# Expert weights in two transfers of 2 MB, and result blocks stored from the scalar engine with four buffers

**Profiler page.** How to read it: one execution, slowest core, us unless ns; L and a number is a source line. 1 busy time by engine, 2 the same in 40 slices (tenths; PEclk the granted TensorE clock), 3 DMA queues, 4 the chain that set the end, 5 groups by cost and what they waited for, 6 DMA issues and landing times. The chain is left out here.

```text
span 1827.5 us, 33887 instructions
## 1 busy us (share of the span) xinstructions
PE 1324.5 (72%) x13500; PEld 843.2 (46%) x13501; DVE 608.0 (33%) x1528; ACT 402.1 (22%) x755; POOL 108.1 (6%) x132
## 2 busy tenths in 40 slices
PE   4899998796866666598977498976685655565554
PEld 2577876574433333354544376745442332333232
DVE  1778418744210111111111877088410100010002
ACT  2311114412211111122212413153121111111111
POOL 1000000000000000000002004100000000000001
PEclk8899999897988889899989699998797877777776
DMA  9575216315899999998862644352479999999992
GB/s 360 191 281 189 98 54 259 124 64 231 347 417 422 419 419 420 375 374 318 333 276 65 247 164 140 137 230 95 185 321 420 419 419 423 417 422 418 421 399 83
DMA packets 108311, 520.72 MB, mean 285 GB/s; under 512 B 16693, under 2 KB 17070, under 8 KB 99806
## 3 DMA queue, kind: packets, MB, share of 16 engines
q1 hardware_dynamic: 94338, 502.77, 68.5%
q0 software_dynamic: 13712, 17.11, 2.9%
q10 hardware_dynamic: 204, 0.07, 0.0%
HBM read 499.74 MB, written 20.06 MB: 284 GB/s over the span
## 5 line engine op out<-in xcount | busy, mean ns | idle before, releaser
L1239 PE MATMUL bank<-arena 128*32 128x256 f32 x5184 | 347.3, 427 | 119.2 <-DMA arena<-in_e_w_gu_dram 102.4
L1239 PEld LDWEIGHTS bank<-arena 128*32 128x32 f32 x5184 | 186.1, 124 | 280.0 <-DMA arena<-in_e_w_gu_dram 112.0
L1293 DVE TENSOR_TENSOR arena<-arena,bank 128x128 f32<-128x128 f32 x81 | 23.4, 288 | 776.0 <-ACT arena L1312 776.0
L249 PE MATMUL bank<-place_r 128*128 128x512 f32 x512 | 206.8, 404 | 15.0 <-DVE place_r L244 10.7
L250 PE MATMUL bank<-place_r 128*128 128x512 f32 x512 | 202.6, 396 | 0.0
L251 PE MATMUL bank<-place_r 128*128 128x512 f32 x512 | 202.0, 395 | 0.0
L1251 PE MATMUL bank<-arena 128*32 128x256 f32 x2592 | 199.2, 459 | 3.1 <-issue 2.3
L1317 ACT ACTIVATE arena<-bank 128x256 f32 x81 | 31.0, 383 | 614.3 <-DMA ys<-arena 539.4
L1244 PE MATMUL bank<-ident,arena 128*128 128x128 f32 x81 | 30.6, 377 | 171.4 <-DVE arena L1293 171.4
L1222 PE MATMUL bank<-S,arena 128*32 128x256 f32 x2096 | 131.0, 385 | 11.0 <-DVE arena L1278 11.0
L1251 PEld LDWEIGHTS bank<-arena 128*32 128x32 f32 x2592 | 92.2, 129 | 83.6 <-issue 52.7
(11 more groups left out here) (259 smaller groups left out, 1251.0 us busy)
## 6 DMA issues: line engine op xcount, KB each, us to landing
arena<-in_e_w_gu_dram SPq DMA_DIRECT2D x62, 4096.0 KB, 20.4
arena<-in_e_w_dn_dram SPq DMA_DIRECT2D x64, 2048.0 KB, 18.2
arena<-in_ada_w_dram SPq DMA_DIRECT2D x24, 2048.0 KB, 7.9
arena<-in_m_w_in_dram SPq DMA_DIRECT2D x8, 2048.0 KB, 8.5
arena<-in_d_w_in_dram SPq DMA_DIRECT2D x6, 2048.0 KB, 8.2
ys<-arena POOLq DMA_DIRECT2D x81, 128.0 KB, 14.3
ys<-S SPq DMA_DIRECT2D x1, 8192.0 KB, 33.6
arena<-in_e_w_gu_dram SPq DMA_DIRECT2D x4, 2048.0 KB, 12.5
```

The lines of the kernel that those rows point to most:

```text
L249: pe.matmul(to, lh, rl, start=start, stop=False)
L1239: last = pe.matmul(bank[1][32 * q:32 * q + 32, 0:256], lhs, w[:, :, q * P:(q + 1) * P], start=(k == 0), stop=(k == KT - 1), skip_group_che ...
```

**Timings so far.**

| | before |
|---|---|
| median of 3 runs | 1827.14 us |
| the profiled execution, its own time | 1829.21 us |
| its span in the trace | 1827.5 us |
| TensorE matmul busy | 1324.5 us (72%) |
| ScalarE busy | 402.1 us (22%) |
| moved by DMA | 520.72 MB, mean 285 GB/s |
| expert stage of layer 0, first gate-and-up matmul | at 448.9 us |
| last gate-and-up matmul of layer 1 | at 1796.8 us |

**Task.**

```python
def expert_block(args):
    t_blk, e = args
    xb = xt[t_blk]
    g_, u_ = jnp.split(xb @ w_gu[e], 2, axis=-1)
    return (jax.nn.silu(g_) * u_) @ w_dn[e]

y = lax.map(expert_block, (tok_buf.reshape(nblk, MOE_BLOCK), blk_e))
y = y.reshape(cap, -1) * gate_buf[:, None].astype(y.dtype)
return jax.ops.segment_sum(y, tok_buf, num_segments=n_tok)
```

**Modification.** Every gate-and-up load becomes two transfers of 2 MB (before, only two of the 64 were split), each with a semaphore of its own, and TensorE waits for the second half only when it comes to it, at k = 4. The result buffers become four. GpSimd's part is gone. ScalarE issues the store of block t-1 on its own queue in block t, after block t's silu and after the copy of the gathered rows; the store still waits until all earlier stores have landed. The copy into `yb` keeps its wait, counted for four buffers.

```diff
--- before.py
+++ after.py
@@ -192,7 +192,7 @@
     slot_key = sb("slot_key", [P, 2, TILES])
 
     ys = nc.dram_tensor("ys", (YROWS, D), F32, kind="Internal").ap()
-    tabd = nc.dram_tensor("tabd", (2, 2 * NE + 1), I32, kind="Internal").ap()
+    tabd = nc.dram_tensor("tabd", (4, 2 * NE + 1), I32, kind="Internal").ap()
 
     G = S2[:, :, 0:D]
     MASK_ROW = MASK[:].rearrange("p a b -> p (a b)")[:, 0:D]
@@ -207,7 +207,7 @@
     multiplied = {}
 
 
-    gu_loaded = [sem(f"gu_loaded{s}") for s in range(3)]
+    gu_loaded = [[sem(f"gu_loaded{s}_{half}") for half in range(2)] for s in range(3)]
     dn_loaded = [sem(f"dn_loaded{s}") for s in range(3)]
     rw_loaded, gates_loaded = sem("rw_loaded"), sem("gates_loaded")
 
@@ -1142,18 +1142,14 @@
     N_OF = [len(range(s, NE, 3)) for s in range(3)]
 
 
-    GATE_UP, LOW, HIGH = slice(0, KT), slice(0, KT // 2), slice(KT // 2, KT)
-    IN_HALVES = {(0, 1), (1, 2)}
-
-
-    def gate_up_landed(layer, s, i):
-
-        halves = sum((earlier, s) in IN_HALVES for earlier in range(layer + 1))
-        return (i + layer * N_OF[s] + 1 + halves) * 16
-
-    def load_gate_up(eng, layer, e, s, ks=GATE_UP):
+    LOW, HIGH = 0, 1
+
+
+    def load_gate_up(eng, layer, e, s, halves=(LOW, HIGH)):
         src = e_w_gu[layer].rearrange("e (p k) n -> p e k n", p=P)
-        eng.dma_start(gu_w[s][:, ks, :].unsqueeze(1), src[:, bass.ds(e, 1), ks, :]).then_inc(gu_loaded[s], 16)
+        for half in halves:
+            ks = slice(half * KT // 2, (half + 1) * KT // 2)
+            eng.dma_start(gu_w[s][:, ks, :].unsqueeze(1), src[:, bass.ds(e, 1), ks, :]).then_inc(gu_loaded[s][half], 16)
 
     def load_down(eng, layer, e, s):
         src = e_w_dn[layer].rearrange("e (k p) n -> p e k n", p=P)
@@ -1162,12 +1158,12 @@
     @phase
     def experts(layer, tiles):
         nt = len(tiles)
-        a0 = PLACE["x"]
+        a0, YB = PLACE["x"], 4
         xg, xT = region(a0, 256), region(a0 + 256, 256)
         sg, av, aT = (region(a0 + 512 + i * P, P) for i in range(3))
-        yb = region(a0 + 1024, 2 * 256)
-        both = region(a0 + 1536, 2, nt * B)
-        pick = region(a0 + 2048, nt, B)
+        yb = region(a0 + 1024, YB * 256)
+        both = region(a0 + 1024 + YB * 256, 2, nt * B)
+        pick = region(a0 + 1280 + YB * 256, nt, B)
         key = slot_key[:, :, 0:nt]
         rows = [S1[:, 0, :], S1[:, 1, :], G[:, 0, :], G[:, 1, :]]
         picked, gath, xg_c, xt_t, xt_c, gu_mm, si_, a_, at_t, at_c, dn_mm, yc, yst, oh, kd = (sem(f"moe{layer}_{n}") for n in (
@@ -1194,23 +1190,14 @@
                     sp.wait_ge(dn_mm, t0 + nb)
                     load_down(sp, layer, e, s)
 
+                for row in range(YB):
+                    sp.dma_start(tabd[row:row + 1, :], tab[0:1, :]).then_inc(yst, 16)
+                    sp.wait_ge(yst, 16 * (row + 1))
                 with sp.Fori(1, NE // 3) as i:
                     for s in range(3):
                         refill(i * 3 + s, s, i)
                 for s in range(NE % 3):
                     refill(NE // 3 * 3 + s, s, NE // 3)
-
-            @block.gpsimd
-            def _(pool):
-                for row in range(2):
-                    pool.dma_start(tabd[row:row + 1, :], tab[0:1, :]).then_inc(yst, 16)
-                    pool.wait_ge(yst, 16 * (row + 1))
-                n = total(pool)
-                with pool.Fori(0, n) as t:
-                    pool.wait_ge(yc, t + 2)
-                    pool.wait_ge(yst, (t + 2) * 16)
-                    pool.dma_start(quarters(ys, t), yb[:, bass.ds((t % 2) * 256, 256)]).then_inc(yst, 16)
-                pool.wait_ge(yst, (n + 2) * 16)
 
             @block.tensor
             def _(pe):
@@ -1231,8 +1218,9 @@
 
                 def one_block(t, s, i):
                     pe.wait_ge(xt_c, t + 1)
-                    pe.wait_ge(gu_loaded[s], gate_up_landed(layer, s, i))
                     for k in range(KT):
+                        if k % (KT // 2) == 0:
+                            pe.wait_ge(gu_loaded[s][2 * k // KT], (i + layer * N_OF[s] + 1) * 16)
                         w = gu_w[s][:, k, :].rearrange("p (h n) -> p h n", h=2)
                         lhs = xT[:, (k % 2) * P + (k // 2) * B:(k % 2) * P + (k // 2) * B + B]
                         for q in range(4):
@@ -1304,18 +1292,31 @@
                     act.wait_ge(gath, t + 1)
                     act.activation(xg, bank[4][:, 0:256], ACT.Copy).then_inc(xg_c, 1)
 
-                act.activation(yb[:, 0:1], eps[:], ACT.Copy).then_inc(yc, 1)
-                n = total(act)
-                rows_out(0)
-                with act.Fori(0, n) as t:
+                def store(t):
+
+                    act.wait_ge(yc, t + 2)
+                    act.wait_ge(yst, (t + YB) * 16)
+                    act.dma_start(quarters(ys, t), yb[:, bass.ds((t % YB) * 256, 256)]).then_inc(yst, 16)
+
+                def one_block(t, before):
                     act.wait_ge(gu_mm, t + 1)
                     act.activation(sg, bank[1][:, 0:P], ACT.Silu).then_inc(si_, 1)
                     act.wait_ge(xt_t, t + 1)
                     rows_out(t + 1)
+                    if before is not None:
+                        store(before)
                     act.wait_ge(dn_mm, t + 1)
                     act.wait_ge(yst, (t + 1) * 16)
-                    act.activation(yb[:, bass.ds((t % 2) * 256, 256)], bank[3][:, 0:256], ACT.Copy).then_inc(yc, 1)
-                act.wait_ge(yst, (n + 2) * 16)
+                    act.activation(yb[:, bass.ds((t % YB) * 256, 256)], bank[3][:, 0:256], ACT.Copy).then_inc(yc, 1)
+
+                act.activation(yb[:, 0:1], eps[:], ACT.Copy).then_inc(yc, 1)
+                n = total(act)
+                rows_out(0)
+                one_block(0, None)
+                with act.Fori(1, n) as t:
+                    one_block(t, t - 1)
+                store(n - 1)
+                act.wait_ge(yst, (n + YB) * 16)
                 act.activation(sg[:, 0:1], eps[:], ACT.Copy).then_inc(yc, 1)
 
 
@@ -1719,12 +1720,12 @@
 
     def under_output0(sp):
         load_gate_up(sp, 0, 0, 0)
-        load_gate_up(sp, 0, 1, 1, HIGH)
+        load_gate_up(sp, 0, 1, 1, [HIGH])
         load_down(sp, 0, 1, 1)
 
     def under_norm0(sp):
         load_down(sp, 0, 0, 0)
-        load_gate_up(sp, 0, 1, 1, LOW)
+        load_gate_up(sp, 0, 1, 1, [LOW])
 
     def under_route0(sp):
         load_gate_up(sp, 0, 2, 2)
@@ -1739,10 +1740,10 @@
 
     def under_norm1(sp):
         load_down(sp, 1, 1, 1)
-        load_gate_up(sp, 1, 2, 2, LOW)
+        load_gate_up(sp, 1, 2, 2, [LOW])
 
     def under_route1(sp):
-        load_gate_up(sp, 1, 2, 2, HIGH)
+        load_gate_up(sp, 1, 2, 2, [HIGH])
         load_down(sp, 1, 2, 2)
 
     setup()
```

**Estimate beforehand.** DMA was taken as the limit in most expert stages, with gains where stores hold ScalarE up. Layer 0's 15 and 5 us, layer 1's tail 6 and last stores 2 made 28 us off: 1799 us, range 1781 to 1826.

**After the run.** New time over old: 1.039, so slower.

The changed kernel takes 1899.5 us (median of 4 runs, 1898.7 to 1902.1), against 1828.8 us before (median of 4 runs, the three above and one more): slower, with a ratio of 1.039 (95% interval 1.037 to 1.041). The profiled execution's span grew by 69.4 us, from 1827.5 to 1896.9 us.

What follows compares the result with a forecast made beforehand.

Steps and rivals of the forecast that it cites:

- the change can win nothing: Most expert stages, DMA engines 1.02 and 1.01 busy up to 750 us: no gain was expected there.
- halved weight packets halve its wait: Stores beside gate-and-up loads: eight turns with 32 KB packets make 10 us, with 16 KB packets 5 us.
- a store lands in about 9 us: Store landing under load: from 14.3 us for 128 KB to about 9 us, below an expert's 15 us.
- the 28 us hoped for: Whole kernel: the summed gains in layer 0, both layers' tails and the last stores, giving 1799 us.
- the move alone wins little: Stores moved to ScalarE with four buffers: little gain; if the landing time stays, the time stays near 1825 us.
- 15 of the 24 us of idle DMA in layer 0: Layer 0 from 750 us on, DMA share 0.84: 15 us won of 24 us idle in three 50 us slices.
- 5 us at its tail: Layer 0's tail: 5 us won, an estimate from the 7.5 us TensorE stood in layer 1's tail.
- 6 us in the tail of layer 1: Layer 1's tail, where TensorE stood 7.50 us behind a copy waiting for a store: 6 us won.
- 2 us at the last stores: The two last stores: 2 us won by going without GpSimd's 0.69 us issue.
- The strongest way to slower: Loaded stretches: stores land in 16 us, some 44 blocks lose about 1 us each, 1871 us; slower had chance 0.09.

**Why the prediction was wrong.**

The main cause of the slower time: a result block stored through ScalarE's queue is eight packets of 1 KB for each DMA engine. Beside the stream of weights they are served so seldom that the store lands (its last packet ends) 15.2 to 15.6 us after its issue, more than the 15.0 us in which one expert's weights arrive (6.29 MB at 420 GB/s). Stores follow each other one at a time and ScalarE waits for each, so the blocks run at the pace of the landings, one in 16.1 us under load. Two runs show it: with the change's order and waits kept and only the transfer issued by GpSimd the kernel took 1798.6 us instead of 1899.5; with ScalarE's queue kept and the same 128 KB in two packets per engine instead of eight it took 1758.4 us.

Point by point:

- "Where the DMA engines are the limit (1.01 to 1.02 busy) the change can win nothing." This held. With every gate-and-up load in two halves and nothing else changed, layer 1's expert stage, from the first to the last gate-and-up matmul, took 453.7 us instead of 468.1. But from its start to the landing of the last expert weights it took 453.9 us, and 454.4 before (by the packet records). The gain is the tail: 13.7 us passed before from that landing to the last gate-and-up matmul, and none with the halves. Layer 0's stage took 501.6 us instead of 533.9: 20.8 us of that came while weights streamed, where the DMA share had been 0.84 from 750 us on, and 11.5 us in the tail.
- "A store's packets take turns with the weights' packets, so halved weight packets halve its wait." On GpSimd's queue this held. With the loads halved alone the page's landing fell from 14.3 to 7.3 us and the kernel took 1784.1 us instead of 1829.3. Take the half microseconds, between a store's first and last packet, in which gate-and-up weights alone start beside it. There 1.0 weight packets start for each store packet with 32 KB weight packets and 1.1 with 16 KB ones, and a turn of an engine takes about 1.2 us (one 32 KB packet takes 1.24 us at 26 GB/s) and 0.7 us. The Trainium skill, page "DMA: Bandwidth & Descriptors", section "Queues, rings and completion order", states that each engine goes round robin between its queue rows, draining a whole packet of one, typically some 9 to 17 descriptors, before it switches. That the queues take turns agrees with the trace of GpSimd's queue, at one packet of the profile for one; no run here shows how a packet of the profile relates to those descriptors.
- "After the change a store lands in about 9 us." This is the step that failed. The turn was worked out from GpSimd's 14.3 us and carried over to ScalarE's queue. There, counted in the same way, 3.5 weight packets of 16 KB start for each store packet and a turn takes about 2.3 us; beside down weights it takes 0.9 us. The landing was 15.2 to 15.6 us. With the stores moved alone and the loads left whole it was 15.4 to 15.6 us, and the kernel took 1906.2 us. So the 28 us hoped for turned into 71 us lost.
- "The dependencies hardly change, so the move alone wins little." That waits count alike was right, but the store is also issued later, behind the next silu. With GpSimd issuing the transfers, keeping the change's order and ScalarE's wait took 1798.6 us, and GpSimd storing freely 1776.7 us: a cost of 22 us by the medians, 27 by the ratios to the kernel before (0.986 and 0.971).
- "15 of the 24 us of idle DMA in layer 0 come back, and 5 us at its tail." With the halves alone they did, and more (20.8 and 11.5 us). With the whole change the opposite came. The DMA share from 700 to 850 us was 0.79, 0.73 and 0.80, and TensorE's waits for the hidden activations grew from 33.4 to 140.4 us between 460 and 960 us. At 284 GB/s, as from 750 to 800 us, one expert's weights take 22 us, more than one landing, and layer 0 has 47 blocks for 32 experts. So the likely reason is that an expert of several blocks needs several landings before its weight slot comes free; it was not followed expert by expert.
- "6 us in the tail of layer 1, 2 us at the last stores." TensorE stood 7.25 us in the tail, where it had stood 7.50; with the halves alone the tail gave back 13.7 us. The last stores, with no weights beside them, did land sooner, 2.95 us against mostly 3.5 to 4.1, and what follows layer 1's last gate-and-up matmul is 2.0 us shorter, as forecast.
- "The strongest way to slower: landing in 16 us, 44 blocks lose 1 us each, 1871 us." The mechanism is the one that happened, though it was given a chance of 0.09, and the pace was right (a store every 16.1 us, 15.1 before). The sum was 28 us short. Layer 1 lost 26.8 us on 28 loaded stores, about 1 us each. Layer 0 lost 48.1 us on 29. The late issue has a part in that: with GpSimd issuing, the change's order made layer 0's stage 15.6 us longer and layer 1's none. The rest was not separated.

**What to carry to other kernels.**

On ScalarE's queue, beside a saturating weight stream, the same 128 KB landed in 15.2 us as eight packets per DMA engine and in 5.0 us as two. So don't price a small store by its bytes: ask for its landing time under load on the very queue that will carry it, and try it in few, long rows. Stores that each wait for the one before are a pipeline stage of their own; compare their landing time with the period of the stage, and keep that wait off an engine whose next operation others need. A bundle of changes can hide a gain: here the halved loads alone gained 45 us and the moved stores alone cost 77. Nor do such parts add up: together they cost 71, because the store's landing on ScalarE's queue had become the limit, whatever the loads did.

**What the runs showed of the hardware.**

- The same store, issued by GpSimd, is 32 packets of 4 KB and 96 of 16 bytes; issued by ScalarE, 128 of 1 KB. Without other traffic ScalarE's lands sooner (2.95 us against mostly 3.5 to 4.1 us), under load later (15.2 against 7.8 us in layer 0, both with halved weight loads).
- Under load the first packet of a store starts 3.4 to 4.3 us after its issue on either queue, and 0.8 to 1.3 us after it without load (medians of each layer in each run). On ScalarE's queue the mean under load was 3.5 us with one or two packets per engine and 4.1 to 4.2 us with eight.
- On ScalarE's queue the time from the start of the first packet to the end of the last was 0.7 us for one packet per engine, 1.5 us for two (of 4 KB) and 11.1 us for eight. It isn't proportional: the second packet adds 0.8 us, the six behind it 1.6 us each.
- Why a turn on ScalarE's queue lets 3.5 gate-and-up packets pass (3.6 with whole loads), and on GpSimd's about one, is open: the queues and the shapes of the packets differ together. A store of 128 packets of 1 KB on GpSimd's queue was not tried.
- With the first block of each layer taken out of ScalarE's loop, 2 activation table loads of 1.28 us were left at silu instead of 81 (2.6 instead of 103.9 us). With GpSimd storing and the loop whole again there were 81. What that is worth in the total was not measured.
